# Two more weight buffers out of the DMA descriptor scratch, the key columns of x loaded from SyncE's queue, and other places for the side steps, in an encoder layer on eight cores

### What does this kernel compute?

```python
hproj = x @ w_in
na_qkv, ml_q, ml_k, ml_v, ml_o, ml_gates, merge_g = split(hproj)
y_na = neighborhood_attention(q, k, v, rpb)        # 16 heads x 64, 8 x 16 windows on an 8 x 64 grid, with a bias
y_ml = mlstm_branch(ml_q, ml_k, ml_v, ml_o, ml_gates, conv, norm)   # 4 heads x 256, forward and backward,
                                                   # conv + silu on q and k, a weighted sum over all 512 tokens
g_na, g_ml = split(sigmoid(merge_g))
mixed = g_na * (y_na @ w_branch_na) + g_ml * (y_ml @ w_branch_ml)
x = layer_norm(ALPHA * x + mixed @ w_out)
gate, val = split(x @ w_up)                        # 2 x 5504 columns
f = (gelu(dwconv(gate)) * val) @ w_down
x = layer_norm(ALPHA * x + f)
```

### Which lines change?

Three things are edited. First, the descriptor scratch is 1 KB in place of 16 KB, all buffers move down by 15 KB, the small constants move to 216 KB, and the space becomes two more raw buffers, at 40 and 208 KB, that exist for all tiles. Second, the four pieces of the key columns are issued by SP, each just ahead of one of the weight tiles 15 to 18, and no longer by POOL; they use semaphores that were there already. Third, the tables of side steps have other entries. ACT also waits for the constants ahead of its first convolution, which has no step before it now that did.

```diff
-RAW_SLOTS = [(0, 0, 0), (8, 0, 0), (16, 0, 0), (24, 0, 0), (178, 0, 0, 11), (186, 0, 0, 11), (72, 12, T_X_FREE), (80, 12, T_X_FREE),
+RAW_SLOTS = [(0, 0, 0), (8, 0, 0), (16, 0, 0), (24, 0, 0), (178, 0, 0, 11), (186, 0, 0, 11), (40, 0, 0), (208, 0, 0), (72, 12, T_X_FREE), (80, 12, T_X_FREE),
...
+X_KEY_FIRST = next(n for n, (_, _, free) in enumerate(RAW_PLAN) if free >= T_X_FREE)
+X_KEY_BEFORE = [X_KEY_FIRST + n for n in range(4)]
...
-    nc = bass.Bass("TRN2", target_bir_lowering=False)
+    nc = bass.Bass("TRN2", target_bir_lowering=False, dynamic_dma_scratch_size=1024)
...
-        ARENA = 16640
+        ARENA = 1280
...
-        at = [40.0]
+        at = [216.0]
...
                 if free:
                     sp.wait_ge(s["w_used"], free)
+                if n in X_KEY_BEFORE:
+                    piece = X_KEY_BEFORE.index(n)
+                    sp.dma_start(xk_raw[:, 4 * piece:4 * piece + 4, :], xkey_d[:, 4 * piece:4 * piece + 4, :]).then_inc(piece_in[piece], 16)
...
-            pool.wait_ge(s["w_used"], T_X_FREE)
-            for n in range(4):
-                pool.dma_start(xk_raw[:, 4 * n:4 * n + 4, :], xkey_d[:, 4 * n:4 * n + 4, :]).then_inc(xk_in[n], 16)
...
-                act.wait_ge(xk_in[n], 16)
+                act.wait_ge(piece_in[n], 32)
...
             def k_centre(j):
+                if j == 0:
+                    act.wait_ge(s["par_in"], PAR_DONE)
...
-    ("mT", 3): 106, ("merge_gate", 2): 60, ("merge_gate", 3): 62.5, ("merge_gate", 5): 73, ("merge_gate", 6): 77,
+    ("merge_gate", 0): 53, ("merge_gate", 2): 60.5, ("merge_gate", 3): 62.5, ("merge_gate", 5): 73, ("merge_gate", 6): 77,
```

More of the change, by code:

```diff
@@ L93 @@
[L93 to L96, removed]
+    ("gate_parts",): 7.5, ("gate_weights",): 5, ("k_centre", 1): 3, ("k_centre", 2): 5, ("k_centre", 5): 9.5,
@@ new lines @@
+    ("ml_sum", 1, 0): 28, ("ml_sum", 1, 1): 29, ("ml_sum", 2, 0): 34, ("ml_sum", 2, 1): 34.5, ("ml_sum", 3, 0): 36.5,
+    ("na_exp", 0): 41.5, ("na_exp", 1): 44.5, ("na_exp", 2): 48.5, ("na_exp", 3): 50.5, ("na_exp", 4): 53.5,
+    ("na_exp", 5): 56.5, ("na_exp", 6): 61.5, ("na_pT", 0): 46, ("na_pT", 1): 48.5, ("na_pT", 6): 67, ("na_y", 1): 52.5,
+    ("na_y", 2): 56.5, ("na_y", 3): 60.5, ("na_y", 4): 62.5, ("na_y", 5): 65.5, ("na_y", 6): 68.5, ("na_y", 7): 71.5,
+    ("nk_out", 0): 20.5, ("nk_out", 1): 21.5, ("nk_out", 2): 22.5, ("nk_out", 4): 28.5, ("nk_out", 5): 29.5,
@@ new lines @@
+    ("nk_out", 6): 29.5, ("nk_out", 7): 29.5, ("nq_columns",): 29.5, ("nq_out", 1): 26.5, ("nv_out", 0): 36, ("nv_out", 1): 40,
+    ("o_gate", 1): 46.5, ("q_conv", 0): 16, ("q_conv", 1): 16.5, ("q_out", 0): 13, ("q_out", 1): 14.5, ("q_sigmoid",): 19.5,
+    ("x1_columns", 0): 120.5, ("x1_columns", 1): 120.5, ("x1_columns", 2): 120.5, ("x1_columns", 3): 120.5, ("x80",): 2.5,
+    ("x96", 0): 4, ("x96", 1): 8, ("xk", 0): 10.5, ("xk", 1): 11.5, ("xk", 2): 12.5, ("xs", 2): 77.5, ("xs", 3): 78.5,
+    ("yml",): 91.5,
@@ L108 @@
[L108 to L112, removed]
+    ("ax", 1): 79.5, ("ax", 7): 82.5, ("branch_ml", 0): 95.5, ("branch_ml", 1): 98, ("branch_ml", 2): 99.5,
@@ new lines @@
+    ("ml_first", 2): 34, ("ml_first", 3): 36.5, ("ml_gate",): 88.5, ("ml_max", 0, 0): 21.5, ("ml_max", 0, 1): 22,
+    ("ml_max", 1, 0): 25.5, ("ml_max", 1, 1): 26, ("ml_max", 2, 0): 31, ("ml_max", 2, 1): 31.5, ("ml_max", 3, 0): 33,
+    ("ml_max", 3, 1): 34.5, ("ml_recip",): 87.5, ("ml_scale", 0): 22, ("ml_scale", 2): 32, ("ml_scale", 3): 35,
+    ("ml_second", 0): 24, ("ml_second", 2): 34.5, ("ml_second", 3): 37.5, ("ml_stats",): 87.5, ("ml_var",): 87.5,
+    ("ml_weigh", 0, 1): 23, ("ml_weigh", 1, 0): 26, ("ml_weigh", 1, 1): 26.5, ("ml_weigh", 3, 0): 35, ("ml_weigh", 3, 1): 35.5,
@@ new lines @@
+    ("na_divide", 0): 42, ("na_divide", 1): 46.5, ("na_divide", 2): 50.5, ("na_divide", 3): 53.5, ("na_divide", 4): 56.5,
+    ("na_divide", 5): 59.5, ("na_divide", 6): 64, ("na_scores", 1): 43, ("na_scores", 6): 60.5, ("na_scores", 7): 61,
+    ("na_y", 0): 53, ("na_y", 2): 57.5, ("na_y", 3): 60.5, ("na_y", 4): 64.5, ("na_y", 5): 70.5, ("na_y", 6): 73,
+    ("na_y", 7): 74.5, ("q_conv", 0): 16.5, ("q_conv", 1): 17, ("residual", 1): 112.5, ("residual", 2): 114,
+    ("residual", 3): 117, ("rows",): 8, ("scaled_identity",): 4.5, ("x1_columns", 0): 120.5, ("x1_columns", 1): 121.5,
@@ L119 @@
+    ("na_values", 7): 72, ("nq_transposes",): 31, ("q_transposes",): 16, ("y_transposes",): 91,
 }
@@ L179, in quarter @@
     turn = IN_QUARTERS.index(n)
-    return q + 3 * (turn % 2), turn // 2 + 1
+    return q + 3 * (turn % 2), 2 * (turn // 2) + 1 - (turn // 2) * (q + 3 * (turn % 2) > 3)
 class Link:
@@ L284, in build_program @@
         scratch = small("scratch", [T_OWN, 1])
-        assert at[0] <= 48
+        assert at[0] <= 222.75
         xT_raw = sb("xT_raw", [P, KB, S], 104)
@@ L368, in build_program @@
         raw_in = [sem(f"raw_in{i}") for i in range(len(RAW_SLOTS))]
-        x_in = raw_in[6:6 + len(X_PIECES)]
+        x_in = raw_in[8:8 + len(X_PIECES)]
         piece_in = [sem(f"piece_in{i}") for i in range(6)]
-        xk_in = [sem(f"xk_in{i}") for i in range(4)]
         bias_in = [sem(f"bias_in{i}") for i in range(4)]
```

37 lines of the change are left out of this document (15 added, 22 removed).

### What does the profiler show before the change?

One profiled execution on the slowest core, in us unless ns is written; L12 is line 12 of the kernel. 1 busy time (PEld: TensorE's weight loads), 2 busy tenths in 40 slices (PEclk: granted clock), 3 DMA queues, 4 the chain that ended last, 5 costly groups with the idle time before them and its releaser, 6 DMA issues.

```text
span 960.9 us, 12488 instructions; the slowest of 8 cores (944.3 to 960.9 us)
## 1 busy us (share of the span) xinstructions
PE 867.8 (90%) x4107; PEld 615.1 (64%) x4107; DVE 741.4 (77%) x699; ACT 624.3 (65%) x590; POOL 28.2 (3%) x57
## 2 busy tenths in 40 slices
PE   7999979999999799999998969998977877878787
PEld 5886756979776466699765636765544544545554
DVE  4442559875868789867799878997887887877887
ACT  4432439463568889666686649876676666766775
POOL 0300010000000000110000000000000000000000
PEclk8888877999999899999999979998999999999999
DMA  9922369675569999997799999999999999999992
GB/s 277 330 93 88 133 200 296 247 239 185 198 219 324 345 347 342 338 339 271 253 338 337 338 338 345 332 343 337 342 334 347 338 338 338 344 341 332 330 346 98
DMA packets 43502, 278.65 MB, mean 290 GB/s; under 512 B 5356, under 2 KB 5932, under 8 KB 12512
## 3 DMA queue, kind: packets, MB, share of 16 engines
q1 hardware_dynamic: 39600, 265.83, 81.5%
q0 software_dynamic: 3840, 12.03, 4.0%
HBM read 277.26 MB, written 0.54 MB: 289 GB/s over the span
## 4 chain that ended last, share of the span: by engine, by line
PE 57%; DMA 26%; DVE 7%; ACT 5%; issue 5%; ACTq 0%; DVEq 0%; POOL 0%; SPq 0%; POOLq 0%
PE ps L1237 56%; DMA raw<-w 24%; DVE wlo L820 4%; ACT whi L473 3%; DMA xk_raw<-xkey 2%; PE ps L1240 1%; DVE glu L1100 1%; DVE side L1096 0%; ACT gate_s L473 0%; DVE smax L926 0%; DVE st L1107 0%; DVE sc L924 0%; ACT L583 0%; ACT x L656 0%; ACT sc L583 0%
## 5 line engine op out<-in xcount | busy, mean ns | idle before, releaser
L820 DVE TENSOR_TENSOR wlo<-raw,whi 128x2048 fp32r<-128x2048 f32 (+2 forms) x263 | 565.6, 2174 | 98.9 <-ACT whi L473 97.5
L473 ACT ACTIVATE whi<-raw 128x2048 fp32r<-128x2048 f32 (+2 forms) x263 | 474.8, 1820 | 164.6 <-DMA raw<-w 109.3
L1237 PE MATMUL ps<-whi,x_hi 128*80 128x512 f32 (+1 forms) x224 | 94.0, 420 | 4.4 <-ACT whi L473 4.4
L1237 PE MATMUL ps<-whi,x_lo 128*80 128x512 f32 (+1 forms) x224 | 92.0, 411 | 0.0
L1237 PE MATMUL ps<-whi,x1T_hi 128*80 128x512 f32 (+1 forms) x176 | 69.6, 395 | 4.2 <-DVE x1T_lo L820 3.6
L1237 PE MATMUL ps<-whi,x1T_lo 128*80 128x512 f32 (+1 forms) x176 | 69.2, 393 | 0.0
L1237 PE MATMUL ps<-wlo,hT 128*64 128x512 f32 x172 | 47.9, 394 | 17.6 <-DVE wlo L820 17.5
L1237 PE MATMUL ps<-wlo,x_hi 128*80 128x512 f32 (+1 forms) x224 | 63.6, 407 | 0.2 <-DVE wlo L820 0.2
L1237 PE MATMUL ps<-wlo,x_own 128*64 128x512 f32 (+1 forms) x176 | 51.8, 420 | 7.8 <-DVE wlo L820 7.8
L1237 PE MATMUL ps<-whi,hT 128*128 128x512 f32 (+1 forms) x200 | 55.1, 398 | 0.0
L1237 PE MATMUL ps<-whi,x_own 128*128 128x512 f32 (+1 forms) x176 | 54.7, 438 | 0.0
(11 more groups left out here) (248 smaller groups left out, 1306.2 us busy)
## 6 DMA issues: line engine op xcount, KB each, us to landing
raw<-w SPq DMA_DIRECT2D x239, 1024.0 KB, 19.2
raw<-w SPq DMA_DIRECT2D x8, 768.0 KB, 23.9
raw<-w SPq DMA_DIRECT2D x16, 256.0 KB, 11.6
x_tok<-xtok POOLq DMA_DIRECT2D x16, 256.0 KB, 8.7
xT_raw<-xT SPq DMA_DIRECT2D x2, 1024.0 KB, 15.5
xk_raw<-xkey POOLq DMA_DIRECT2D x4, 512.0 KB, 19.1
wml<-a_dram POOLq DMA_DIRECT2D x4, 320.0 KB, 10.1
bias<-bias POOLq DMA_DIRECT2D x8, 160.0 KB, 6.0
```

The source lines that it names most:

```text
L473: copy = lambda o, i, **kw: nc.scalar.activation(o, i, ACT.Copy, **kw)
L820: return tt(o, i, high.bitcast(F32), ALU.subtract)
L1237: return nc.tensor.matmul(o, a, b, start=start, stop=stop, skip_group_check=True)
```

### What were the times without the change?

| | |
|---|---|
| time before, median of 3 runs | 953.72 us (953.23 to 956.54) |
| profiled execution, its own time | 962.49 us |
| its span on the slowest core (core 1) | 960.9 us; cores 944.3 to 960.9 |
| PE, DVE, ACT busy, share of the span | 90%, 77%, 65% |
| moved from HBM and back | 278.65 MB, mean 290 GB/s |
| chain of work that ended last | PE 57%, DMA 26%, DVE 7%, ACT 5%, issue 5% |

### What was predicted before the run?

The prediction took the last 480 us to be bound by the loads. Ring 6.3, key pieces 6 and side steps 4 sum to 16.3 us; 953.7 less that is 937.4, stated as 938 us, whole range 929 to 950.

### What happened to the run time?

The edit saved 1.1% of the run time.

| | before | after |
|---|---|---|
| median, us | 953.8 (4 runs, 953.2 to 956.5) | 945.2 (4 runs, 944.2 to 947.9) |
| ratio, after to before | | 0.9887, 95% interval 0.9845 to 0.9928 |
| ratio in a second series, on another chip ("after, once more" below) | | 0.9877, interval 0.9852 to 0.9903 |
| slowest core in that second series, us | 956.9 | 945.1 |
| mean over the eight cores in that second series, us | 949.3 | 937.6 |

The changed kernel is about 1.1% faster. In microseconds that is 8.6 between the two medians of four runs, and 11.7 in the second series. The forecast was 938 us with a range of 929 to 950: direction and range hold, the number is 7 us too low, and 945.2 lies outside the 931 to 943 us that the forecast gave itself, in the range of the rival with chance 0.20.

What follows compares the result with a forecast made beforehand.

Steps and rivals of the forecast that it cites:

- the rival with chance 0.20: At tile 13 or after tile 54 a wait stays, or a moved step opens another of 5.9 us; 941 to 949 us.
- Two more buffers, 6.3 us: From about tile 88, in the load-bound stretch, every load comes two tiles earlier, 3.15 us each; bounds 0 and 6.3.
- Key pieces, 6 us: At tile 13, SP issuing the key pieces removes most of PE's wait; 6 us, bounds 2.0 and 8.
- one tile each in between, 4.6 us: Around tiles 15 to 18, later key pieces follow with one tile between them, 4.6 us at 340 GB/s.
- I take 3 to 4: Near tile 15, the first key piece lands 3 to 4 us after issue, between 1.7 and 8.7.
- some comes back at tiles 16 to 20: After tile 13, ACT must catch up with its delayed work, so some of the gain is lost; no size given.
- Side steps, 4 us after tile 54: At the wait after tile 54, moved steps and fewer DMA waits save 4 us; bounds 0 and 8.1.
- I cost these at nothing, covered by conversions 3 tiles ahead: Most table entries move by 0.5 or 1 and cost 0, covered by 8.4 us of conversions ahead.
- Scratch of 1 KB: Smaller descriptor scratch costs 0: nothing shows in the trace, and POOL's transfers are ordered early.
- if POOL's issues spread out: Sign that the prediction is wrong: POOL's DMA issues become spaced out; no size given.
- The slower rival: At the mLSTM values, small scratch throttles POOL's `x_tok` loads; about +75 us, 1010 us or more; chance 0.05.
- mostly idle: Up to about 126 us PE is busy all the time and the DMA engines are mostly idle.

Runs made afterwards that it cites:

- after, once more: The changed kernel run again unchanged on another chip, against the kernel before: ratio 0.9877 (0.9852 to 0.9903).
- tables alone: The kernel before with only the three new side-step tables and ACT's wait for the constants: ratio 0.9999 (0.9981 to 1.0017).
- ring only: The kernel before with only the two more buffers and the 1 KB scratch, old key pieces and tables: ratio 1.0011 (0.9997 to 1.0026).

### Why was the prediction right and where it was wrong?

**Two more buffers, 6.3 us: right in mechanism and size.** Beyond what PE is early, the loads are 6.3 us earlier in the changed kernel, and 5.5 to 6.9 in all nine kernels with the ring. The pace came out close to the 3.15 us for a tile of the prediction (37.0 us for the 12 tiles up to 220, or 3.1 each, median over the cores). But the buffers were not free of charge (below).

**Key pieces, 6 us: 4.5 us measured.** Tile 13 gave its full 7.1 us. The step that was off is the spacing of the later pieces, "one tile each in between, 4.6 us". On core 5 ACT copies the second at 125.61 and the third at 134.84 us, 9.2 us apart, and the third is what PE then lacks. The landing of the first, "I take 3 to 4" us, came true on core 1 (3.7) and not on core 5 (7.2), where it costs ACT 1.51 us. The prediction named what came of it ("some comes back at tiles 16 to 20") but gave it no size; it is 3 us and more on the cores that are late.

**Side steps, 4 us after tile 54: 4.1 measured.** Bounds and value hold, and the wait that stays, 3.1 us, is just above "2 to 3 us". The tables alone give 3.0 of it and the ring alone 0.3.

**"I cost these at nothing, covered by conversions 3 tiles ahead": wrong in both directions.** One entry, the fourth residual, lengthened the first layer norm by 2.6 us, and the DMA engines lost 2.0 us there, which reach the end. With the new tables tiles 80 to 119 take 1.0 us more (0.4 with the tables alone). And the entries of the first eight positions are worth 9 us, since without them the ring's price falls due.

**Scratch of 1 KB, "I cost it at 0": wrong step, covered by the one above.** GpSimd issued eight loads, then stopped twice, and with the two extra tiles that cost 8.7 us at tile 6 in ring only. The prediction's own sign, "if POOL's issues spread out", did show. The slower rival named the mechanism but looked at `x_tok`, late in the kernel, where six loads in a row show a pause of 0.2 us. What failed is the reason given for the 0, that GpSimd's "transfers are ordered early". The kernel before already had ACT waiting for the last of the 14 at the start (core 7, again):

```profile
57.03 0.85 ACT L473 ACTIVATE x_hi<-x_raw 128x768 fp32r<-128x768 f32 x1 [9.32 <-DMA x_raw<-xwide]
```

Behind that stands a misreading: "up to about 126 us" the DMA engines are not "mostly idle". The page of the kernel before has them at 0.9 and more in its first two slices, up to 48 us, which is where the constants and the wide x are loaded (one digit for each 24 us):

```profile
DMA  9922369675569999997799999999999999999992
```

That the total still fell into the range is luck in this respect: two steps that the prediction took to cost nothing, the scratch and the early entries, happened to cancel.

**The sum, 16.3 us.** By the median core it is 12.2. PE ends tile 79 8.2 us earlier (4.5 + 4.1, less 0.4 of small ones), the ring adds 6.3, and the pause of the loads at layer norm 1 takes 2.0, which makes 12.5. The last load is 11.2 us earlier, where the prediction had about 16. Whether the slowest core also fell further behind the rest is open: it is 5.8 us above the mean of the cores in the first series of the changed kernel and 4.7 in the second; in the kernel before it is 3.6 to 6.1. The rival in which a wait stays or a moved step opens another, 941 to 949 us, describes this better than the forecast: the key pieces moved part of their wait to tile 16, and layer norm 1 got a longer one. (Its own sum gives 942.4 to 943.4 us, not 943 to 944.)

### What carries over to other kernels?

A buffer pool that pays for itself with space from elsewhere has to be tested with its price: count how many DMAs of GpSimd's queue are issued back to back, and look at what waits for the last of them, above all in the first microseconds. Parts of a change that give nothing alone can be worth most of it together, so a part's ledger by stages says more than its time. Where a stretch is paced by loads, a wait of the compute engines is refunded only as far as the loads run on meanwhile: look at the DMA share beside the wait, since at layer norm 1 a wait longer by 3 us was enough to fill the ring again and cost 2 us.
